# Norm weights spread by their transfer, and the opening of a one-core encoder layer put in a new order

## The edit

The norm gain is no longer loaded as one row and spread over the partitions by two matmuls with a row of ones into a PSUM bank; the transfer itself writes the row to all 128 partitions. The first weight tile is loaded behind the load of tile 3 instead of ahead of it. ScalarE squares tiles 0 to 2 first, then tile 3 after the high parts of tile 0, and from tile 4 on squares tile p + 2 behind the high parts of tile p instead of ahead of them; it splits the first weight tile after the high parts of tile 1 instead of 2. VectorE normalises tiles 0 to 2 first, then tile 3 behind the low parts of tile 0, tiles 4 and 5 behind those of tile 3, and later tiles p + 2 behind the low parts of tile p instead of ahead of them. GpSimd makes the low part of the first weight tile after the root of tile 3 instead of 5. TensorE turns the small parameters after tile 2 instead of 4, and the four half chunks follow the turns of tiles 3, 4, 7 and 8 instead of 5, 6, 7 and 9.

```diff
--- before.py
+++ after.py
@@ -171,7 +171,7 @@
 NORM_ORDER = [META_TILE] + list(range(PT + 1))
 CHUNK_TILES = [4, 7, 10]
 
-C_HALVES = {5: (0, range(KC // 2)), 6: (0, range(KC // 2, KC)), 7: (1, range(KC // 2)), 9: (1, range(KC // 2, KC))}
+C_HALVES = {3: (0, range(KC // 2)), 4: (0, range(KC // 2, KC)), 7: (1, range(KC // 2)), 8: (1, range(KC // 2, KC))}
 
 
 def front(c, d):
@@ -199,8 +199,7 @@
             yt = c.sb(conv, "y_conv", [P, LIVE])
             c.sb(conv, "room_for_w3", [P, 960])
             with ExitStack() as norm:
-                gb = c.sb(norm, "norm_gain", [1, D])
-                ones = c.sb(norm, "ones", [1, P])
+                gb = c.sb(norm, "norm_gain", [P, D])
                 b80 = c.sb(norm, "bias_rows", [80, P])
                 cw3 = c.sb(norm, "conv_w_rows", [3, D])
                 st16 = c.sb(norm, "state_rows", [NB * 2, D])
@@ -219,7 +218,7 @@
         outs = c.sb(ctx, "gates_out", [P, 2, LIVE])
 
     x_in = [c.sem(f"x_in{i}") for i in range(4)]
-    gain_in, gain_ok, small_in = c.sem("norm_gain_in"), c.sem("norm_gain_spread"), c.sem("small_in")
+    gain_in, small_in = c.sem("norm_gain_in"), c.sem("small_in")
     made = c.sem("constants_made")
     squared, mean_ok, rstd_ok = c.sem("x_squared"), c.sem("x_mean"), c.sem("x_rstd")
     normed, turned = c.sem("x_is_normed"), c.sem("x_turned")
@@ -282,10 +281,9 @@
                 sp.wait_ge(normed, p - 3)
             sp.dma_start(xr[0:rows[p], p % 4, :], source(t)).then_inc(x_in[p % 4], 16)
             if p == 0:
-                sp.dma_start(gb[:, :], d["norm_g"]).then_inc(gain_in, 16)
-            if p == 2:
+                sp.dma_start(gb[:, :], d["norm_g"].to_broadcast([P, D])).then_inc(gain_in, 16)
+            if p == 3:
                 load_conv(0, 0)
-            if p == 3:
                 sp.dma_start(b80[:, :], d["b_in"].rearrange("o (n p) -> (o n) p", p=P)).then_inc(small_in, 16)
                 sp.dma_start(cw3[:, :], d["conv_w"][0]).then_inc(small_in, 16)
                 sp.dma_start(st16[:, :], d["state_conv"][0].rearrange("b j c -> (b j) c")).then_inc(small_in, 16)
@@ -343,8 +341,7 @@
         w.start_pool(pool)
         pool.memset(c.ident[:, :], 0.0).then_inc(made, 1)
         pool.memset(half[:, :], -0.5).then_inc(made, 1)
-        pool.memset(ones[:, :], 1.0).then_inc(made, 1)
-        pool.wait_ge(made, 3)
+        pool.wait_ge(made, 2)
         pool.affine_select(out=c.ident[:, :], in_=c.ident[:, :], compare_op=ALU.not_equal, fill=1.0, base=0,
                            pattern=[[-1, P]], channel_multiplier=1).then_inc(made, 1)
         for p, n in enumerate(rows):
@@ -354,13 +351,13 @@
             pool.wait_ge(mean_ok, p + 1)
             pool.tensor_tensor(rs[0:n, p:p + 1], ms[0:n, p:p + 1], half[0:n, p:p + 1],
                                ALU.pow).then_inc(rstd_ok, 1)
-            if p == 5:
+            if p == 3:
                 w.split_lo(pool, 0, 0)
         w.split_lo(pool, 0, 1)
 
         for n, m in enumerate((c.identb, c.mask, c.mask_s)):
             pool.memset(m[:, :], 0.0).then_inc(made, 1)
-            pool.wait_ge(made, 4 + 2 * n + 1)
+            pool.wait_ge(made, 3 + 2 * n + 1)
             if n == 0:
                 pool.affine_select(out=m[:, :], in_=m[:, :], compare_op=ALU.not_equal, fill=1.0, base=0,
                                    pattern=[[-1, P]], channel_multiplier=1).then_inc(made, 1)
@@ -368,7 +365,7 @@
 
                 pool.affine_select(out=m[:, :], in_=m[:, :], compare_op=ALU.is_gt, fill=HIDDEN, base=0,
                                    pattern=[[-1, P]], channel_multiplier=1).then_inc(made, 1)
-        pool.wait_ge(made, 10)
+        pool.wait_ge(made, 9)
 
         pool.affine_select(out=c.mask_s[:, :].rearrange("p (b j) -> p b j", j=DS),
                            in_=c.mask_s[:, :].rearrange("p (b j) -> p b j", j=DS),
@@ -411,15 +408,10 @@
             if KC - 1 in ks:
                 mm.then_inc(full, 1)
 
-        pe.wait_ge(made, 4)
-        pe.wait_ge(gain_in, 16)
-        for j in range(2):
-            mm = pe.matmul(c.bank_z[:, j * 512:(j + 1) * 512], ones[:, :], gb[:, j * 512:(j + 1) * 512],
-                           start=True, stop=True)
-        mm.then_inc(gain_ok, 1)
+        pe.wait_ge(made, 3)
         for p in range(TILES):
             turn(p)
-            if p == 4:
+            if p == 2:
                 pe.wait_ge(small_in, 48)
                 pe.transpose(small_bank[:, 0:80], b80[:, :], c.ident[0:80, 0:80])
                 for k in range(KC):
@@ -498,13 +490,15 @@
                                ACT.Copy).then_inc(hi_ok, 1)
 
         act.sem_inc(s_ok, 3)
-        square(0)
-        square(1)
+        for p in range(3):
+            square(p)
         for p in range(TILES):
-            if p + 2 < TILES:
+            hi(p)
+            if 2 <= p < TILES - 2:
                 square(p + 2)
-            hi(p)
-            if p == 2:
+            if p == 0:
+                square(3)
+            if p == 1:
                 w.split_hi(act, 0, 0)
             if p == 5:
                 w.split_hi(act, 0, 1)
@@ -585,7 +579,7 @@
             if p >= 3:
                 dve.wait_ge(turned, 2 * (p - 2))
             dve.scalar_tensor_tensor(out=xn[0:n, p % 3, :], in0=xr[0:n, p % 4, :],
-                                     scalar=rs[0:n, p:p + 1], in1=c.bank_z[0:n, 0:D],
+                                     scalar=rs[0:n, p:p + 1], in1=gb[0:n, :],
                                      op0=ALU.mult, op1=ALU.mult).then_inc(normed, 1)
 
         def lo(p):
@@ -597,13 +591,17 @@
                                   c.xh[:, 4 * j:4 * j + 4, c0:c1].bitcast(F32), ALU.subtract).then_inc(lo_ok, 1)
 
         dve.sem_inc(d_out, 2)
-        dve.wait_ge(gain_ok, 1)
-        normalise(0)
-        normalise(1)
+        dve.wait_ge(gain_in, 16)
+        for p in range(3):
+            normalise(p)
         for p in range(TILES):
-            if p + 2 < TILES:
+            lo(p)
+            if p == 0:
+                normalise(3)
+            if p == 3:
+                normalise(4)
+            if 3 <= p < TILES - 2:
                 normalise(p + 2)
-            lo(p)
             if p == 5:
                 dve.wait_ge(small_turned, 1)
                 dve.tensor_copy(c.bias[:, :], small_bank[:, 0:80]).then_inc(small_out, 1)
```

## What the kernel has to compute

```python
def rmsnorm(x, g):
    xf = x.astype(jnp.float32)
    y = xf * lax.rsqrt(jnp.mean(xf * xf, axis=-1, keepdims=True) + EPS)
    return (y * g.astype(jnp.float32)).astype(x.dtype)

def in_projection(x, norm_g, w_in, b_in, q_norm_g, k_norm_g):
    xn = rmsnorm(x, norm_g)
    p = jnp.einsum('btd,de->bte', xn, w_in) + b_in
    b_c, c_c, h_c, z_c, q, k, v, z_s, g_c, g_s = jnp.split(p, SPLIT_OFFSETS, axis=-1)
    ...
```

## Baseline

| | us |
|---|---|
| time, median of 3 runs | 1652.15 (1651.07 to 1654.95) |
| time of the profiled execution | 1653.65 |
| span of the profiled execution | 1651.8 |
| TensorE busy with matmuls | 1628.7 (99%) |
| VectorE busy | 576.8 (35%) |
| ScalarE busy | 513.9 (31%) |
| GpSimd busy | 380.3 (23%) |

### Profiler output for the unedited kernel

The page is one execution under the profiler, slowest core; times in us unless marked ns, Lnnn a source line. Parts: engine busy times, 40 slices in busy tenths (PEclk is TensorE's granted clock), DMA queues, the critical chain, the costliest instruction groups (busy, mean ns, idle before and its releaser), DMA issues.

```text
span 1651.8 us, 26701 instructions
## 1 busy us (share of the span) xinstructions
PE 1628.7 (99%) x10565; PEld 1540.1 (93%) x10565; DVE 576.8 (35%) x960; ACT 513.9 (31%) x1219; POOL 380.3 (23%) x350
## 2 busy tenths in 40 slices
PE   7999999999999999999999999999999999999999
PEld 6999999999999999998989898999999898899977
DVE  5334234233300000035444453535263534555211
ACT  6212222112112111225344443434343535522300
POOL 3112122112121222323131212121211212722400
PEclk8999999999999999999999999999999999999999
DMA  5111111111322222343242424243332236743432
GB/s 170 39 39 51 38 38 45 31 51 38 123 100 78 83 70 98 93 130 102 55 132 71 118 58 132 65 121 82 99 101 85 54 94 223 221 159 124 156 102 102
DMA packets 221109, 155.81 MB, mean 94 GB/s; under 512 B 8790, under 2 KB 207014, under 8 KB 220764
## 3 DMA queue, kind: packets, MB, share of 16 engines
q1 hardware_dynamic: 221020, 154.57, 30.8%
HBM read 121.89 MB, written 32.65 MB: 94 GB/s over the span
## 4 chain that ended last, share of the span: by engine, by line
PE 92%; DMA 3%; SPq 1%; POOL 1%; ACT 1%; issue 1%; DVE 1%; ACTq 0%; DVEq 0%; POOLq 0%
PE bank_p L73 17%; PE bank_p L75 17%; PE bank_p L74 17%; PE bank_o L1250 4%; PE bank_z L1196 4%; PE bank_z L75 3%; PE bank_z L73 3%; PE bank_z L74 3%; PE bank_s L73 3%; PE bank_s L75 3%; PE bank_s L74 3%; PE bank_t L1237 2%; PE bank_o L75 2%; PE bank_o L73 2%; PE bank_o L74 2%; PE bank_t L1209 2%
## 5 line engine op out<-in xcount | busy, mean ns | idle before, releaser
L73 PE MATMUL bank_p<-x_hi,w_hi 128*128 128x384 f32 (+1 forms) x768 | 259.4, 338 | 1.0 <-ACT c_part L521 0.7
L75 PE MATMUL bank_p<-x_hi,w_lo 128*128 128x384 f32 (+1 forms) x768 | 258.2, 336 | 0.0
L74 PE MATMUL bank_p<-x_lo,w_hi 128*128 128x384 f32 (+1 forms) x768 | 258.1, 336 | 0.0
L156 POOL TENSOR_TENSOR w_lo<-w_raw,w_hi 128x1024 fp32r<-128x1024 f32 x56 | 139.1, 2484 | 514.2 <-ACT w_hi L151 514.2
L73 PE MATMUL bank_p<-wqkv_hi,x_hi 128*128 128x384 f32 x576 | 199.4, 346 | 0.0
L75 PE MATMUL bank_p<-wqkv_hi,x_lo 128*128 128x384 f32 x576 | 193.4, 336 | 0.0
L74 PE MATMUL bank_p<-wqkv_lo,x_hi 128*128 128x384 f32 x576 | 193.0, 335 | 0.0
L73 PEld LDWEIGHTS bank_p<-x_hi,w_hi 128*128 128x128 f32 x768 | 144.7, 188 | 3.8 <-DVE conv_out L658 2.8
L74 PEld LDWEIGHTS bank_p<-x_lo,w_hi 128*128 128x128 f32 x768 | 144.7, 188 | 0.0
L75 PEld LDWEIGHTS bank_p<-x_hi,w_lo 128*128 128x128 f32 x768 | 144.7, 188 | 0.0
L1071 POOL TENSOR_SCALAR qk_meansq<-qk_sumsq 128x2 f32<-128x2 f32 (+1 forms) x80 | 15.3, 192 | 493.9 <-ACT squares L1352 493.9
(11 more groups left out here) (301 smaller groups left out, 3353.3 us busy)
## 6 DMA issues: line engine op xcount, KB each, us to landing
w_raw<-in_w_in SPq DMA_DIRECT2D x48, 512.0 KB, 3.6
cache_k_rows<-in_cache_k SPq DMA_DIRECT2D x64, 256.0 KB, 3.8
cache_v_rows<-in_cache_v SPq DMA_DIRECT2D x64, 256.0 KB, 4.5
wqkv_raw<-in_w_in SPq DMA_DIRECT2D x24, 512.0 KB, 4.7
m_part_scratch<-gates_out SPq DMA_DIRECT2D x8, 576.0 KB, 2.8
gate_scratch<-gates_out SPq DMA_DIRECT2D x8, 576.0 KB, 2.8
gate_s<-gate_scratch SPq DMA_DIRECT2D x8, 576.0 KB, 3.9
m_part<-m_part_scratch SPq DMA_DIRECT2D x8, 576.0 KB, 4.9
```

The lines of the kernel that those rows point to most:

```text
L73: pe.matmul(out, lh(k), rh(k), start=k == 0, stop=False)
L74: pe.matmul(out, lh(k), rl(k), start=False, stop=False)
L75: mm = pe.matmul(out, ll(k), rh(k), start=False, stop=k == KC - 1)
L156: pool.tensor_tensor(self.lo[:, s, :, :], self.raw[:, s, :, :], self.hi[:, s, :, :].bitcast(F32), ALU.subtract).then_inc(self.lo_ok, 1)
```

## Expected

TensorE was taken to bound the kernel, with only the opening changed: a lead of almost 5 us, lost twice, left the third chunk 0.8 to 2.9 us later (middle 1.9), hence 1654.0 us, range 1650.4 to 1657.5.

## Measured

Run time stayed within half a per cent, up by 0.43%.

| | before | after |
|---|---|---|
| time, median (lowest to highest), 6 runs each, us | 1651.75 (1650.98 to 1655.85) | 1660.2 (1658.2 to 1662.12) |
| ratio to before, 95% interval | | 1.0043 (1.003 to 1.0056) |
| span of the profiled execution, us | 1651.8 | 1657.4 |
| first half chunk of C starts, us | 22.81 | 19.04 |
| third chunk of C starts, us | 37.77 | 42.76 |

The kernel became slower, and the time lies above the stated range. (The ratio is not the quotient of the two medians; that is 1.0051 and lies inside the interval.) The first half product starts 3.77 us earlier, as meant, yet the third chunk of C starts 4.99 us later and the first product of h 6.43 us later. From 60 to 400 us the two traces have the same TensorE time (339.76 us of 340), so this delay is made before 50 us.

The account below looks back on a forecast made before the run.

Parts of the forecast that it names:

- The lead, about 5 us at the first half product: Opening on TensorE: the first half product of C starts near 18 us instead of 22.81 us, almost 5 us earlier.
- The lead lost because squares and normalisations from the fifth tile on follow the parts of an earlier tile, near 5.5 us for two tiles: Opening, from the fifth tile: squares follow earlier high parts, normalisations low parts; near 5.5 us per two tiles, TensorE waits between turns.
- No half behind the last turn: some 2.7 us of wait: Behind the last turn: no half hides high parts, table load and first c_part; TensorE waits some 2.7 us, before 0.72 us.
- The last turn between 35.9 and 38 us, the third chunk between 38.6 and 40.7 us, 0.8 to 2.9 us later than before: End of the opening: 35.9 us with early halves at full clock, 38 us at low; third chunk's delay, middle 1.9 us.
- The strongest other side, an earlier third chunk: Opening: tiles land sooner, early halves at full clock, last turn ends near 33 us, third chunk near 36 us; 1650.3 us.

## Review

### Why the prediction was wrong

The main cause of the slowdown is where the four half chunks of the first C product now stand. They are the halves of its first two chunks of tokens; TensorE computes them between its turns, the transposes of the normalised token tiles. Behind the turns of tiles 3, 4, 7 and 8 they leave TensorE nothing to do between the turns of tiles 5, 6 and 7 and behind the last turn. With only their places put back, behind the turns of tiles 5, 6, 7 and 9, the changed kernel took 1656.05 us, ratio 1.0020 (1.001 to 1.003) to before instead of 1.0043 (1.003 to 1.0056). These intervals just touch; in the traces the first product of h came 4.35 us earlier. With only their places changed, the kernel before became slower, ratio 1.0076 (1.0061 to 1.009); a part of that is a wait of 4.35 us for the weights' low part, which the changed kernel makes earlier. Forecast had been 1654.0 us (1650.4 to 1657.5 us); measured were 1660.2 us.

- **The lead, about 5 us at the first half product.** Right in kind: it started at 19.04 us instead of 22.81 us, 3.77 us earlier; forecast was 18 us.
- **The lead lost because squares and normalisations from the fifth tile on follow the parts of an earlier tile, near 5.5 us for two tiles.** This is the step that failed. Its pace was right (5.04 us from the turn of tile 5 to that of tile 7), and so was the lost time in kind (waits of 0.99, 1.92 and 0.54 us on TensorE between 26 and 33 us), but the order was not the reason: with the order put back the kernel took 1661.38 us, ratio 1.0053 (1.0037 to 1.007), and TensorE waited 0.81 and 3.30 us for low parts instead. The missing half chunks are the reason: with them back behind the turns of tiles 5, 6, 7 and 9, and the new order kept, TensorE was busy for 11.47 us of 11.50 from 21.4 to 32.9 us. The prediction charged the waits to the order, and not to the halves that had filled them.
- **The early half also holds up a turn; what that costs by itself is not shown.** While TensorE computes the first half, 19.04 to 22.59 us, tile 4, normalised at 20.14 us, waits for its turn, and ScalarE idles for 4.09 us. From 20 to 26 us VectorE works for only 2.71 us of 6, and from 26 to 32 us both are nearly full (5.74 us for ScalarE, 5.18 us for VectorE) while TensorE waits for them. In the kernel before, the first half held up the turn of tile 6 in the same way (its banks were free at 23.65 us, it was turned at 26.82 us), and TensorE had no wait until 37.05 us, because half chunks stood behind the next turns.
- **No half behind the last turn: some 2.7 us of wait.** Right: the wait for c_part, which ScalarE empties from the bank that the third chunk needs, was 2.72 us, 0.72 us before. With that half alone put back it was 0.64 us, and the kernel took 1657.72 us, ratio 1.0032 (1.002 to 1.0044).
- **The last turn between 35.9 and 38 us, the third chunk between 38.6 and 40.7 us, 0.8 to 2.9 us later than before.** Mis-sized: TensorE was done with the last turn at 40.04 us, and the third chunk started at 42.76 us, 4.99 us later. Besides the waits above, the first half of chunk 1 took 3.74 us instead of 2.19 us, at a granted clock of 0.55 instead of 1.00; the lower clock had been weighed for the early halves alone.
- **The clock behind the wait for c_part.** Left out of the sum: the third chunk began at the lower level, 0.32 us from matmul to matmul, and took 5.70 us instead of 4.26 us. The 1.44 us lie behind the start that the sum ended with. Together: 2.99 us of later turns, 2.00 us of wait, 1.44 us of clock make the first product of h 6.43 us later (48.46 instead of 42.03 us).
- **The strongest other side, an earlier third chunk.** It needed the last turn near 33 us; it did not come, though the tiles' loads held nothing up after the first half.
- **Not foreseen: the gain as an SBUF operand.** The normalisation and GpSimd's operations wait for each other; the last normalisation took 3.13 us instead of 1.28 us. In the changed kernel this is hidden behind the halves: with the gain read from PSUM it took 1660.37 us, ratio 1.0043 (1.0027 to 1.006). With the halves put back it comes to light: the last turn then waited 3.12 us for a normalisation of 3.36 us, and with the halves put back and the gain read from PSUM the kernel took 1654.86 us, ratio 1.0007 (0.9999 to 1.0016). That interval overlaps the one with the halves alone, so how much of the remaining 0.2% is the gain's stays open. The transfer of the gain and the new order of the opening were kept there, so together they cost no more than that interval allows, 0.16%.

### What to carry to other kernels

Look for what a block of work hides where it stands now, before it is moved. The half product behind the last turn hid high parts, a table load and the emptying of a bank; the halves behind the turns of tiles 5 and 6 hid that two tiles need some 5 us on ScalarE, GpSimd and VectorE before their turns. An early start of the block did not make up for that: the lead of 3.77 us became a delay of 4.99 us. A wait that opens on TensorE can cost more than its length, because the lower clock may follow: here 1.44 us on top of 2.72 us. It does not always: with the halves put back a wait of 3.12 us was followed by the full clock.

### What the runs showed of the hardware

- A normalisation on VectorE with two SBUF inputs and GpSimd hold each other up. The last normalisation started at 34.66 us, during GpSimd's low part of the weights (34.34 to 36.72 us), and ended at 37.79 us, 1.07 us behind that one's end; alone it takes 1.28 us. The other way round, a mean of 128 x 1 elements, otherwise 0.19 us, started at 10.01 us beside a normalisation and ended at 10.99 us, just behind its end (10.93 us). With the same operand in PSUM both keep their lengths: 1.27 us beside 2.38 us. The Trainium skill, "SBUF — State Buffer", section "SBUF: two separate sides", calls the pair of ports that they share an exclusive lock, which whoever starts first holds for the whole instruction; it counts among its users a VectorE operation with two SBUF inputs, against a GpSimd operation that reads SBUF. These rows agree to within some 0.2 us.
- The opening does not run at the same speed from execution to execution. In three kernels that are alike up to there, one execution each, the first half product started at 18.43, 19.04 and 20.01 us, and the first four transposes of tile 3 took 0.66, 0.66 and 1.11 us. The last two lengths differ as they do between the clock levels, and in the third kernel the matmuls of the first half came every 0.32 us, as at a granted clock of 0.50 elsewhere; yet its rows read a granted clock of 1.00 from 14.50 to 23.00 us, so that the clock is the reason is likely and not shown.
